# A two-layer decoder trunk on eight cores: the spatial bias from one row, scaled rows in other buffers, and the order of the first loads

## The chip, the cores and the metric

The kernel runs on all eight cores of one Trainium2 chip. Each core computes one of the eight sequences of the batch and shares no data with the others. The metric is device microseconds of the slowest core in one execution. The engines of a core are called PE (matrix products), ACT (activation functions), DVE (vector arithmetic), POOL (a second, general engine) and SP (which here only issues DMAs). Each runs its own list of instructions in order, and they wait for each other by semaphores.

## The reference

Two layers with a residual stream x of 2048 tokens by 1024 columns per core, then a last norm. Layer A (mixer 0) and layer B (mixer 1), cut to what matters:

```
h = rms_norm(x, w)
# layer A: gMLP over chunks of 128 positions
u, v, g = split(h @ w_in, 3)
u = gelu(u);  v = layer_norm(gelu(v), ln_w, ln_b)
s = einsum('gts,bnsgc->bntgc', tril(w_s), v) + b_s.T[None, None, :, :, None]
x = x + (u * s * silu(g)) @ w_out
# layer B: convolution of width 4, gated linear recurrence
xb, g = split(rms_norm(x, w) @ w_in, 2)
xc = conv(xb);  r = sigmoid(xc @ gate_a + ..);  i = sigmoid(xc @ gate_x + ..)
a = exp(-8 * r * softplus(-lam));  h_t = a * h_(t-1) + sqrt(1 - a * a) * i * xc
x = x + (h_t * silu(g)) @ w_out
```

The change touches b_s, the spatial bias of layer A (8 groups of 128 values, the same for all channels of a group), the rms_norm of layer B, and the first loads of x and of the weights of v.

## The kernel before

The tokens are worked in four blocks of 512 (tb or s, 0 to 3), each of four tiles of 128 rows (j). Time is laid out by hand in slots: 40 slots for layer A of block s, and layer B of block s - 1 is interleaved with layer A of block s. All engine programs run over the same slots. In slots 0 to 15 of a block PE makes the V units: eight matmuls of 128x512 with bf16 operands, one unit for each of four weight chunks (vw0 to vw3 in the first two blocks, stg after) and four row tiles. In slots 16 to 31 come the units of U and G and the spatial products S, in 32 to 39 the output units of A.

**The norm.** For each row tile ACT squares and sums (norm_sq, L1080), DVE forms the mean (norm_ms), POOL raises it to the power -0.5 (norm_rstd, L713), and ACT multiplies the rows by it (norm_scale, L1094). PE turns the tile with the identity (transposes, L868: eight f32 matmuls of 128x128), and DVE copies it to hTA or hTB (norm_evac, L1290). In layer A of block 0 the scaled rows go to xs0, in B of block 3 to xs3. In layer B of blocks 0 to 2 they are written over their source: `scaled` returns `rows`, a view of xa. Since xa holds the residual x1, which SP spills to DRAM in four parts (spill, semaphores d_sp) after layer A's last additions, norm_scale of B waits for all four:

```
elif kind == "B":
    for t in range(4):
        w.wait_ge(d_sp[t], 16 * (tb + 1))
```

The four tiles of B are scaled by ACT in slots 3, 3, 6 and 6 of the next block, among the gelus of V. PE transposes them after V unit 5 (one tile) and after V unit 6 (three). SP waits, before it loads anything new into xa, until PE has transposed B's tile 3.

**The spatial bias.** S is taken out by DVE with biasT, which combines the column sums of the masked w_s (times ln_b) with b_s. In slot 8 of block 0 (RS_SLOT) PE multiplies wcT_f by a matrix of ones (RS, L992, two f32 products of 128x512), which leaves the sums on all partitions in two banks. In slot 9 DVE builds biasT (L1383, 16 instructions) from these banks and from bs_b, and signals s_bias. bs_b has b_s on every partition; one DMA of SP reads the same 4 KB for each of 128 partitions (L624), behind the DMA of w_s (L623).

**The banks.** PE's results rotate through seven banks of the accumulator, ps1 to ps7, in the order of `psum_units`; the next user of a bank waits until the last has been taken out. RS is taken out at s_bias.

**The first loads.** SP issues tile 0 of x, the parameters, tiles 1 and 2, waits for tile 1 to land, and issues tile 3. POOL issues vw0 and vw1, then computes the four powers of block 0's norm, each when its mean is there, then issues vw2, vw3 and four chunks stg. The weights are f32 in DRAM and bf16 on the core; all of POOL's loads are in one queue.

## Time and profile before

| | us |
|---|---|
| Median of 3 runs | 850.53 |
| The runs | 850.52, 852.58, 850.53 |
| Profiled execution, its own time | 854.99 |
| Its span, slowest core (core 2) | 853.4 |
| Spans of the eight cores | 842.3 to 853.4 |
| PE busy (core 2) | 775.4, 91% |
| DVE, ACT, POOL busy | 566.2, 479.1, 369.0 |

The profile is one execution, recorded on each core. A timeline row has its start, its length, the engine, the line, the operation, output and inputs, the number of instructions, and in brackets how long the engine had been idle and on what it waited. A wait has a total, a count and the longest. A landing is the time from the issue of a DMA to its last byte. Some matmul records are missing in it.

### The profile page before, as it was taken

How to read it: one execution, taken by the hardware profiler on the slowest of the kernel's cores; microseconds unless marked ns; L12 is line 12 of the kernel's file. 1: busy time of each engine (PE TensorE's matmuls, PEld its weight loads, DVE VectorE, ACT ScalarE, POOL GpSimd, SP SyncE). 2: the span in 40 equal slices, each digit the busy share in tenths (PEclk: the TensorE clock that was granted, in tenths of full speed). 3: DMA queues.
4: the chain of work that ended last, by engine and by line, in shares of the span. 5: the costliest groups of instructions: out<-in, count | busy, mean ns of one | idle time of the engine just before them, and what ended most of it. 6: DMA issues, size and time to landing. Idle time of an engine off the chain costs nothing.

```text
span 853.4 us, 14814 instructions; the slowest of 8 cores (842.3 to 853.4 us)
## 1 busy us (share of the span) xinstructions
PE 775.4 (91%) x4638; PEld 458.6 (54%) x4708; DVE 566.2 (66%) x855; ACT 479.1 (56%) x744; POOL 369.0 (43%) x357
## 2 busy tenths in 40 slices
PE   3999889898998999899998999899999899898793
PEld 1544469443444477466543468565644457764472
DVE  1376542367678773456699685365779794679987
ACT  4333430555767764345765974537477766378852
POOL 3205431104566654103565665302475654325572
PEclk9999999999999999899999999999999999999997
DMA  9999999998479799698979789977988882900004
GB/s 174 182 154 172 198 155 184 175 162 114 69 132 184 112 168 181 124 180 114 152 119 210 139 141 179 174 175 116 136 120 164 181 157 68 148 2 1 2 26 173
DMA packets 100012, 117.69 MB, mean 138 GB/s; under 512 B 2400, under 2 KB 94432, under 8 KB 99936
## 3 DMA queue, kind: packets, MB, share of 16 engines
q0 software_dynamic: 78816, 79.43, 66.6%
q1 hardware_dynamic: 21120, 37.30, 13.9%
q8 instruction: 40, 0.66, 0.3%
q14 instruction: 36, 0.29, 0.1%
HBM read 181.48 MB, written 14.68 MB: 230 GB/s over the span
## 4 chain that ended last, share of the span: by engine, by line
PE 58%; DVE 18%; issue 9%; DMA 9%; ACT 4%; POOL 1%; DVEq 1%; ACTq 0%; POOLq 0%; SPq 0%
PE ps L916 13%; PE ps L894 11%; PE ps L883 9%; PE ps L941 7%; PE ps L963 6%; PE ps L933 5%; DVE XC L1453 5%; DMA x<-xa 4%; PE ps L868 3%; DMA stg<-a_pk 3%; PE ps L975 3%; DVE THI L1511 2%; DVE GU L1411 2%; DVE TH L1407 2%; DMA vw<-a_pk 2%
## 5 line engine op out<-in xcount | busy, mean ns | idle before, releaser
L894 PE MATMUL ps<-hTA,stg 128*128 128x512 bf16 x1002 | 230.8, 381 | 10.0 <-DVE TH L1407 5.4
L894 PEld LDWEIGHTS ps<-hTA,stg 128*128 128x128 bf16 x1024 | 98.7, 98 | 125.2 <-issue 15.1
L789 POOL TENSOR_TENSOR vn<-TH,GU 128x512 bf16<-128x512 f32 x64 | 86.4, 1350 | 127.0 <-DVE TH L1418 126.9
L916 PE MATMUL ps<-stg,vn 128*128 128x256 bf16 x1024 | 117.2, 275 | 2.3 <-POOL vn L789 2.3
L1453 DVE SCALAR_TENSOR_TENSOR XC<-ps,par_sb,XC 128x511 f32<-128x511 f32 x144 | 107.8, 748 | 15.9 <-DVE XC L1453 0.9
L916 PEld LDWEIGHTS ps<-stg,vn 128*128 128x128 bf16 x1024 | 100.5, 98 | 17.0 <-issue 2.8
L933 PE MATMUL ps<-hTB,winB 128*128 128x512 bf16 x364 | 87.5, 379 | 7.2 <-DVE XC L1453 4.7
L941 PE MATMUL ps<-hTB,winB 128*128 128x512 bf16 x377 | 88.3, 382 | 0.4
L697 POOL DMA_DIRECT2D stg<-a_pk x56 | 52.2, 935 | 78.9 <-PE ps L883 38.1
L804 POOL TENSOR_TENSOR AQ<-AT 128x512 f32<-128x512 f32 x42 | 48.6, 1173 | 65.2 <-ACT AT L1115 65.2
L1374 DVE BATCH_NORM_STATS2 stats<-vn 128x6 f32<-128x512 bf16 x64 | 42.4, 685 | 51.2 <-ACT vn L1143 51.1
L1407 DVE SCALAR_TENSOR_TENSOR TH<-TH,ps 128x512 f32<-128x512 f32 x64 | 43.5, 680 | 47.4 <-ACT TH L1154 47.4
L1151 ACT ACTIVATE GU<-ps 128x512 f32<-128x512 f32 x64 | 38.1, 596 | 54.0 <-PE ps L894 30.8
L1143 ACT ACTIVATE vn<-ps 128x512 bf16<-128x512 f32 x64 | 37.2, 593 | 55.5 <-PE ps L883 55.3
L1080 ACT ACTIVATE junk<-xa 128x1024 bf16<-128x1024 f32 x28 | 29.5, 1055 | 65.3 <-DVE xa L1501 50.5
L963 PE MATMUL ps<-stg,yTB 128*128 128x256 bf16 x576 | 66.1, 273 | 0.0
L883 PE MATMUL ps<-vw,hTA 128*128 128x512 bf16 x250 | 59.7, 395 | 4.6 <-DMA vw<-a_pk 4.2
L963 PEld LDWEIGHTS ps<-stg,yTB 128*128 128x128 bf16 x576 | 56.3, 98 | 10.6
L1511 DVE TENSOR_TENSOR_SCAN THI<-AT,hstate,THI 128x512 f32<-128x512 f32 x44 | 60.7, 1413 | 1.1 <-POOL THI L772 0.9
L941 PEld LDWEIGHTS ps<-hTB,winB 128*128 128x128 bf16 x384 | 37.5, 98 | 43.4 <-issue 0.8
L933 PEld LDWEIGHTS ps<-hTB,winB 128*128 128x128 bf16 x384 | 36.3, 98 | 45.2 <-issue 7.4
L1411 DVE SCALAR_TENSOR_TENSOR GU<-GU,TH 128x512 f32<-128x512 f32 x64 | 51.0, 798 | 11.1 <-DVE TH L1407 10.8
(127 smaller groups left out, 1191.3 us busy)
## 6 DMA issues: line engine op xcount, KB each, us to landing
stg<-a_pk POOLq DMA_DIRECT2D x56, 1024.0 KB, 13.9
xa<-x SPq DMA_DIRECT2D x32, 512.0 KB, 9.5
stg<-b_out POOLq DMA_DIRECT2D x12, 768.0 KB, 11.9
x<-xa SPq DMA_DIRECT2D x12, 512.0 KB, 10.5
winB<-b_in POOLq DMA_DIRECT2D x4, 1536.0 KB, 33.6
out<-xa SPq DMA_DIRECT2D x12, 512.0 KB, 7.4
vw<-a_pk POOLq DMA_DIRECT2D x4, 1024.0 KB, 20.3
xs<-x SPq DMA_DIRECT2D x4, 512.0 KB, 8.2
```

The lines of the kernel that those rows point to most:

```text
L697: e.dma_start(out=stg[n % 4][:, :].rearrange("p (r n) -> p r n", r=A_ROWS), in_=a_pk_d[p].rearrange("r p n -> p r n")).then_inc(d_stg[n % ...
L789: e.tensor_tensor(out=vn[:, :, cc * 128:(cc + 1) * 128], in0=TH[cc % 2][:, :].rearrange("p (j t) -> p j t", j=4), in1=GU[cc % 2][:, :].rea ...
L883: ins = e.matmul(b[:, :], lhsT=hTA[:, dk, j * 128:(j + 1) * 128], rhs=wt[:, dk, :], start=(dk == 0), stop=(dk == 7))
L894: ins = e.matmul(b[:, :], lhsT=wt[:, h, dk, n0:n0 + 128], rhs=hTA[:, dk, :], start=(dk == 0), stop=(dk == 7))
L916: ins = e.matmul(b[:, j2 * 256:(j2 + 1) * 256], lhsT=vn[:, j, cc * 128:(cc + 1) * 128], rhs=wt[:, cc, :], start=(cc == 0), stop=(cc == NCA ...
L933: ins = e.matmul(x_bank(m)[:, :], lhsT=win(c, dk, 0), rhs=hTB[:, dk, :], start=(dk == 0), stop=(dk == 7))
L941: ins = e.matmul(b[:, :], lhsT=win(c, dk, 1), rhs=hTB[:, dk, :], start=(dk == 0), stop=(dk == 7))
L963: ins = e.matmul(b[:, j2 * 256:(j2 + 1) * 256], lhsT=yTB[:, c, j * 128:(j + 1) * 128], rhs=wt[:, c, :], start=(c == 0), stop=(c == NCB - 1))
L1407: e.scalar_tensor_tensor(out=TH[cc % 2][:, :], in0=TH[cc % 2][:, :], scalar=1.0, in1=bank_of[("G", u)][:, :], op0=ALU.add, op1=ALU.mult).t ...
L1411: e.scalar_tensor_tensor(out=GU[cc % 2][:, :], in0=GU[cc % 2][:, :], scalar=0.5, in1=TH[cc % 2][:, :], op0=ALU.mult, op1=ALU.mult).then_in ...
L1453: ins = e.scalar_tensor_tensor(out=xc_buf(m)[:, sh:512], in0=x_bank(m)[:, 0:512 - sh], scalar=par[:, P_CW + t * 12 + c:P_CW + t * 12 + c + 1],
L1511: e.tensor_tensor_scan(out=thi_buf(m)[:, :], data0=at_buf(m)[:, :], data1=thi_buf(m)[:, :], initial=hstate[:, m % NCB:m % NCB + 1], op0=AL ...
```

## The change

Three parts, in one diff:

1. b_s is loaded as one row of 1024 values into bs_row (in the space of XC, behind ones_m). In slot 8, behind RS, PE multiplies it with a row of ones (BS, two f32 products on one partition), and ACT copies the two banks to bs_b. DVE waits for these copies in place of the DMA.
2. In layer B of blocks 0 to 2, and in none but these, the scaled rows go to xsB, which lies over AT, AQ and two of THI. norm_scale waits for s_T (block 0) or for the last y product of the token block before (s_y) instead of the spills. SP waits for the scaled rows (s_xs) and the spills before it loads into xa.
3. SP issues the four tiles of x at once, and POOL issues vw0 alone ahead of the powers, and vw1 to vw3 between and behind them.

```diff
@@ units of PSUM @@
             if s == 0 and k == RS_SLOT:
-                out += [("RS", 0), ("RS", 1)]
+                out += [("RS", 0), ("RS", 1), ("BS", 0), ("BS", 1)]
...
+    bs_row = Region(xc_at + 512).take("bs_row", [1, 1024], F32)
     xs0 = Region(at_at + 8192).take("xs0", [128, 4, D], F32)
+    xsB = Region(at_at).take("xsB", [128, 4, D], F32)
...
+        if kind == "BS":
+            return s_bs, i + 1
...
+        if kind == "B":
+            return xsB[:, j, :].rearrange("p (q n) -> p q n", q=4)
         return rows(kind, tb, j)
...
@@ SP @@
-        load("A", 0, 1)
-        load("A", 0, 2)
-        w.wait_ge(d_x[1], 16)
-        load("A", 0, 3)
+        for j in range(1, 4):
+            load("A", 0, j)
...
-        e.dma_start(out=bs_b[:, :, :].rearrange("p g t -> p (g t)"),
-                    in_=a_b_s_d.partition_broadcast(128)).then_inc(d_bs, 16)
+        e.dma_start(out=bs_row[:, :], in_=a_b_s_d).then_inc(d_bs, 16)
         for s in range(4):
             if s >= 1:
-                transposed("B", s - 1, 3)
+                w.wait_ge(s_xs, norm_q("B", s - 1) + 4)
+                for q in range(4):
+                    w.wait_ge(d_sp[q], 16 * s)
...
@@ PE @@
+                    w.wait_ge(d_bs, 16)
+                    for half in range(2):
+                        b = bank(("BS", half))
+                        e.matmul(b[:, :], lhsT=ones_m[0:1, :], rhs=bs_row[:, half * 512:(half + 1) * 512],
+                                 start=True, stop=True).then_inc(s_bb, 1)
...
@@ ACT, norm_scale @@
+            elif kind == "B" and tb:
+                w.wait_ge(s_y, NCB * tb)
             elif kind == "B":
-                for t in range(4):
-                    w.wait_ge(d_sp[t], 16 * (tb + 1))
+                w.wait_ge(s_T, 2 * norm_q("A", 1) + 8)
...
@@ ACT, slot 8 @@
+                if s == 0 and k == RS_SLOT:
+                    for half in range(2):
+                        w.wait_ge(s_bb, half + 1)
+                        e.activation(out=bs_b[:, half * 4:(half + 1) * 4, :],
+                                     in_=bank_of[("BS", half)][:, :].rearrange("p (g t) -> p g t", g=4),
+                                     func=AF.Copy).then_inc(s_bs, 1)
...
@@ DVE, slot 9 @@
-                    w.wait_ge(d_bs, 16)
+                    w.wait_ge(s_bs, 2)
```

**PE, the units after RS.** The names are bank<-stationary and moving operand; vw2 and vw3 carry the third and fourth weight chunk. Before, behind the two products of RS in ps4 and ps5:

```order
L883 MATMUL ps6<-vw2_108,hTA_54 128x512 [waits s_vg]
L883 MATMUL ps6<-vw2_108,hTA_54 128x512 x7
L883 MATMUL ps7<-vw2_108,hTA_54 128x512 [waits s_vg]
L883 MATMUL ps7<-vw2_108,hTA_54 128x512 x7
L883 MATMUL ps1<-vw2_108,hTA_54 128x512 [waits s_vg]
L883 MATMUL ps1<-vw2_108,hTA_54 128x512 x7
L883 MATMUL ps2<-vw3_109,hTA_54 128x512 [waits d_vw3,s_vg]
L883 MATMUL ps2<-vw3_109,hTA_54 128x512 x7
L883 MATMUL ps3<-vw3_109,hTA_54 128x512 [waits s_vg]
L883 MATMUL ps3<-vw3_109,hTA_54 128x512 x7
L883 MATMUL ps4<-vw3_109,hTA_54 128x512 [waits s_bias]
L883 MATMUL ps4<-vw3_109,hTA_54 128x512 x7
```

Now, from the two products of RS on:

```order
L1001 MATMUL ps4<-wcT_f_102,ones_m_107 128x512 [waits s_const,s_mask,s_vg]
L1001 MATMUL ps5<-wcT_f_102,ones_m_107 128x512 [waits s_vg]
L1007 MATMUL ps6<-bs_row_104,ones_m_107 128x512 [waits d_bs,s_vg]
L1007 MATMUL ps7<-bs_row_104,ones_m_107 128x512 [waits s_vg]
L892 MATMUL ps1<-vw2_110,hTA_54 128x512 [waits s_vg]
L892 MATMUL ps1<-vw2_110,hTA_54 128x512 x7
L892 MATMUL ps2<-vw2_110,hTA_54 128x512 [waits s_vg]
L892 MATMUL ps2<-vw2_110,hTA_54 128x512 x7
L892 MATMUL ps3<-vw2_110,hTA_54 128x512 [waits s_vg]
L892 MATMUL ps3<-vw2_110,hTA_54 128x512 x7
L892 MATMUL ps4<-vw3_111,hTA_54 128x512 [waits d_vw3,s_bias]
L892 MATMUL ps4<-vw3_111,hTA_54 128x512 x7
```

The unit that waits for s_bias is now the fourth behind RS and BS, the thirteenth of the block, where it was the sixth behind RS, the fifteenth.

**ACT, the scaling of layer B's rows among the gelus of V, block 0.** Before:

```order
L1080 ACTIVATE junk,ss<-xa 128x1024 [waits s_sq]
L1143 ACTIVATE vn<-ps 128x512 [waits s_V] x2
L1094 ACTIVATE xa<-xa,rstd 128x1024 [waits s_rs,d_sp0,d_sp1,d_sp2,d_sp3]
L1094 ACTIVATE xa<-xa,rstd 128x1024
L1143 ACTIVATE vn<-ps 128x512 [waits s_V] x3
L1094 ACTIVATE xa<-xa,rstd 128x1024
L1094 ACTIVATE xa<-xa,rstd 128x1024 [waits s_sq]
```

Now:

```order
L1094 ACTIVATE junk,ss<-xa 128x1024 [waits s_sq]
L1158 ACTIVATE vn<-ps 128x512 [waits s_V] x2
L1109 ACTIVATE xsB<-xa,rstd 128x1024 [waits s_rs,s_T]
L1109 ACTIVATE xsB<-xa,rstd 128x1024
L1158 ACTIVATE vn<-ps 128x512 [waits s_V] x3
L1109 ACTIVATE xsB<-xa,rstd 128x1024
L1109 ACTIVATE xsB<-xa,rstd 128x1024 [waits s_sq]
```

The places in the list are the same; the target and the wait are others.

**POOL, the first loads and powers.** Before:

```order
L701 DMA vw_106<-a_pk 128x8x512
L701 DMA vw_107<-a_pk 128x8x512
L713 TENSOR_TENSOR rstd<-ms,neg_half 128x1 x4
L701 DMA vw_108<-a_pk 128x8x512
L701 DMA vw_109<-a_pk 128x8x512
L697 DMA stg_49<-a_pk 128x8x512
```

Now:

```order
L708 DMA vw_108<-a_pk 128x8x512
L720 TENSOR_TENSOR rstd<-ms,neg_half 128x1
L708 DMA vw_109<-a_pk 128x8x512
L720 TENSOR_TENSOR rstd<-ms,neg_half 128x1 x2
L708 DMA vw_110<-a_pk 128x8x512
L720 TENSOR_TENSOR rstd<-ms,neg_half 128x1
L708 DMA vw_111<-a_pk 128x8x512
L704 DMA stg_49<-a_pk 128x8x512
```

The second weight load has moved behind the first power, the third behind the third.

## Rows read from the trace of the kernel before

**Rows 1.** Spans of the cores: us, mean granted clock of PE.
```profile
core 2: 853.4 us, clock 0.982
core 5: 848.9 us, clock 0.981
```

**Rows 2.** Waits of PE, core 2: waiter <- releaser: us, times, longest.
```profile
PE ps L868 <- ACT xa L1094: 8.8, 3, 3.9
PE ps L894 <- DMA stg<-a_pk: 3.0, 1, 3.0
```

**Rows 3.** Waits of PE, core 5.
```profile
PE ps L868 <- ACT xa L1094: 7.4, 3, 3.0
PE ps L894 <- DMA stg<-a_pk: 0.5, 1, 0.5
```

**Rows 4.** Timeline, core 2, layer B's norm, block 0.
```profile
150.51 10.31 PE L883 MATMUL ps<-vw,hTA 128*128 128x512 bf16 x47
...
155.63 1.03 POOL L713 TENSOR_TENSOR rstd<-ms,neg_half 128x4 f32<-128x4 f32 x1 [3.75 <-DVE ms L1275]
...
162.01 2.19 ACT L1094 ACTIVATE xa<-xa,rstd 128x1024 f32<-128x1024 f32 x2 [5.68 <-DMA x<-xa]
163.41 1.06 PE L868 MATMUL ps<-ident,xa 128*128 128x128 f32 x8 [2.59 <-ACT xa L1094]
...
167.68 2.83 PE L868 MATMUL ps<-ident,xa 128*128 128x128 f32 x24
...
170.34 1.89 PE L883 MATMUL ps<-vw,hTA 128*128 128x512 bf16 x8
```

**Rows 5.** Windows: from:to, us, busy (count) of each engine, PE's clock, DMA share, GB/s.
```profile
164.70:167.70 3.00, 3.00 (x8) 1.16 (x8) 2.92 (x5) 3.00 (x4) 0.00 (x0) 0.50 1.09 159
```

**Rows 6.** Timeline, core 2, layer B's norm, block 1.
```profile
332.69 1.26 POOL L736 TENSOR_TENSOR yTB<-THI,TG 128x512 bf16<-128x512 f32 x1
...
335.26 10.31 PE L883 MATMUL ps<-stg,hTA 128*128 128x512 bf16 x47
...
341.67 1.03 POOL L713 TENSOR_TENSOR rstd<-ms,neg_half 128x4 f32<-128x4 f32 x1 [5.03 <-DVE ms L1275]
...
349.45 1.94 PE L868 MATMUL ps<-ident,xa 128*128 128x128 f32 x8 [3.88 <-ACT xa L1094]
...
357.66 0.59 PE L883 MATMUL ps<-stg,hTA 128*128 128x512 bf16 x2
```

**Rows 7.** Timeline, core 2, layer B's norm, block 2.
```profile
539.13 10.31 PE L883 MATMUL ps<-stg,hTA 128*128 128x512 bf16 x47
...
557.27 5.34 PE L883 MATMUL ps<-stg,hTA 128*128 128x512 bf16 x23
```

**Rows 8.** Timeline, core 2, RS and the bias, block 0.
```profile
38.78 1.88 PE L992 MATMUL ps<-wcT_f,ones_m 128*128 128x512 f32 x4
...
40.49 12.25 PE L883 MATMUL ps<-vw,hTA 128*128 128x512 bf16 x55
...
44.69 4.22 DVE L1383 SCALAR_TENSOR_TENSOR biasT<-ps,par_sb,bs_b 128x128 f32<-128x128 f32 x16
...
52.58 0.59 PE L894 MATMUL ps<-hTA,stg 128*128 128x512 bf16 x2
```

**Rows 9.** Timeline of PE, core 2, where a weight chunk is late.
```profile
107.58 3.61 PE L894 MATMUL ps<-hTA,stg 128*128 128x512 bf16 x15 [3.01 <-DMA stg<-a_pk]
```

**Rows 10.** Timeline and one window (columns as in rows 5), core 2, start.
```profile
18.72 3.57 PE L883 MATMUL ps<-vw,hTA 128*128 128x512 bf16 x8 [4.15 <-DMA vw<-a_pk]
...
10.00:15.00 5.00, 2.50 (x11) 1.72 (x9) 1.44 (x3) 2.19 (x3) 1.01 (x2) 1.00 1.12 197
```

**Rows 11.** Instructions of the tile bs_b: issue of its DMA, and its landing.
```profile
L624 SPq DMA_DIRECT2D bs_b<-a_b_s x1: 562/562/562, 26.7 to 26.7; - x1
...
DMA to landing us min/median/max: 12.3/12.3/12.3
```

**Rows 12.** DMA issues from 359 to 361.5 us: count, KB, us to landing.
```profile
stg<-a_pk POOLq DMA_DIRECT2D x1, 1024.0 KB, 15.9
```

More of the change, by code:

```diff
@@ L273, in build_program @@
     a_w_s_d = din("a_w_s", [128, 8, 128])
-    a_b_s_d = din("a_b_s", [1024])
+    a_b_s_d = din("a_b_s", [1, 1024])
     b_in_d = din("b_in", [4, IN_ROWS, 128, 6144 // IN_ROWS])
@@ L398, in build_program @@
     s_rb = sem("s_rb")
+    s_bb = sem("s_bb")
+    s_bs = sem("s_bs")
     s_wc = sem("s_wc")
@@ L538, in columns @@
             return xs0[:, j, dk * 128:(dk + 1) * 128]
-        if kind == "B" and tb > 0:
-            return xa[:, dk // 2, j * 256 + dk % 2 * 128:j * 256 + dk % 2 * 128 + 128]
+        if kind == "B":
+            return xsB[:, j, dk * 128:(dk + 1) * 128]
         return xa[:, 1 + j, dk * 128:(dk + 1) * 128]
@@ L744, in pool_program @@
                         channel_multiplier=1).then_inc(s_const, 1)
-        for i in range(2):
-            load_vw(i)
+        load_vw(0)
         w.wait_ge(s_const, 2)
-        for j in range(4):
-            norm_rstd("A", 0, j, 1)
-        for i in range(2, 4):
-            load_vw(i)
+        norm_rstd("A", 0, 0, 1)
+        load_vw(1)
+        norm_rstd("A", 0, 1, 1)
+        norm_rstd("A", 0, 2, 1)
+        load_vw(2)
+        norm_rstd("A", 0, 3, 1)
+        load_vw(3)
         for n in range(4):
@@ L1614 @@
         "a_w_s": np.ascontiguousarray(w["a_w_s"][0].transpose(2, 0, 1)),
-        "a_b_s": np.ascontiguousarray(w["a_b_s"][0].reshape(-1)),
+        "a_b_s": np.ascontiguousarray(w["a_b_s"][0].reshape(1, -1)),
         "b_in": in_rows(b_in, IN_ROWS),
```

## The prediction

> **What bounds the kernel now.** I read the spans of the cores first, then the waits of the tensor engine (PE), then the timeline around each long one. The profiled execution took 855.0 us, of which 853.4 are the span of core 2 [rows 1]; 1.6 us lie around it. PE is the bound: outside a few places it works without a gap, one product unit of eight 128x512 matmuls after the other. Six such units take 10.31 us (row of 150.51 in [rows 4]), so 1.72 us each. What shortens the kernel is therefore a gap of PE closed, or PE work taken away, and nothing else. Two gaps matter here. PE waits three times, 8.8 us in all, for the scaled rows of layer B (norm_scale of B), and once, 3.0 us, for a weight chunk [rows 2]. The other cores have the same gaps in other sizes: core 5, whose span is 848.9 us, waits 7.4 us and 0.5 us [rows 3].
>
> **Part 1, layer B's scaled rows in idle buffers.** Before, ScalarE (ACT) scales the rows of xa in place, so it must wait until the four spills of xa to x1 have landed. In block 0 the factors are ready when POOL's power ends at 155.63 + 1.03 = 156.7, and ACT has nothing else to do, but it starts only at 162.0, idle 5.68 us behind the spill; PE has run out of units at 150.51 + 10.31 = 160.8 and gets its first transpose at 163.4 [rows 4]. The change writes the scaled rows to xsB, over AT, AQ and THI, and waits for s_T (layer A's transposes, which PE did before these units) or s_y instead. ACT would start at 156.7 and have two tiles by 159.0, before PE asks at 160.8. The other two tiles stand behind one gelu, whose unit ends at 160.8: about 161.8 to 164.1, while PE's second transpose group starts at 163.4 and needs a tile that is long there.
>
> The gap costs more than its wait. In the stretch right behind it PE's granted clock is 0.50 [rows 5], the lower of its two levels, 1.2 GHz, after an idle time of 2.59 us, and the unit there takes twice its time. So I count the whole stretch from "PE runs out" to "PE is through the four transpose groups and the unit between them". Undisturbed it is 0.89 for the first group, 1.72 for the unit, 2.66 for the other three (the step from 167.68 to 170.34 in [rows 4], three groups): 5.27 us.
> - Block 0: 170.34 - 160.82 = 9.52, so 4.25 us too long.
> - Block 1: 335.26 + 10.31 = 345.57 to 357.66 is 12.09, so 6.82 too long [rows 6].
> - Block 2: 539.13 + 10.31 = 549.44 to 557.27 is 7.83, so 2.56 too long [rows 7].
>
> Sum: 13.6 us. What is late next? In block 1 the factors are there at 341.67 + 1.03 = 342.7. The new wait, s_y, is for the last y product of the token block before, which POOL ends at 332.69 + 1.26 = 334.0 [rows 6]: 8.7 us before it is wanted. SyncE (SP) now waits for s_xs and the spills where it waited for the transposes; ACT's scaling ends ahead of the transposes, so the loads queued behind it (x1's rows, the next x) go out no later. The last token block (B, 3) used other buffers already and gains nothing.
>
> **Part 2, the bias row and two matmuls.** Removed is a DMA of 128 copies of a row (512 KB), which took 12.3 us to land [rows 11], in a stretch in which the weight queue is the only supplier of PE. Added are two f32 matmuls 128x512 from one row, two copies by ACT, and a 4 KB DMA. No row shows a matmul on one partition. Its nearest is the pair for RS with 128 partitions: from 38.78 to the next unit at 40.49, 1.71 us for two [rows 8]. The other bound is the pair at the price of a bf16 matmul (a unit's 1.72 / 8 = 0.22 each), 0.4. I take 1.7, since type and columns are those of the RS pair. The Trainium skill ("FP8 and Floating Point Precision") lets a true FP32 product pass the array four times, and "TensorE: Matmul & The Clock Gate", section Back-to-back issue gap, prices a pass by its columns, not its rows; by both one row of partitions saves nothing, and the pair stands at the upper end, not at 0.4. The trace has 0.86 us for one 128-row f32 matmul, four times its bf16 one; it has none on one row.
>
> That is not the whole cost. The order of the banks moves. All products share seven banks in turn; BS takes two more, so bank ps4, which holds RS until biasT is built (s_bias), comes round to the thirteenth unit instead of the fifteenth. Before, biasT ends at 44.69 + 4.22 = 48.9 and unit 15 starts about then: no gap. After: unit 10 starts at 40.49 + 1.7 = 42.2, three units later it is 47.35, where unit 13 wants ps4. VectorE (DVE) makes the bn_stats of unit 10 ahead of biasT, so biasT moves by the same 1.7: it ends at 50.6. PE waits 3.3 us, then does four units, 6.9, and starts the U and G products at 57.5 instead of 52.58: **+5.0 us**. ACT's two copies (some 0.6 each) lie in the time of unit 10 and cost nothing. The 3.3 us wait can also take the clock down. Idle times of 2.59 and 3.88 us in this trace did [rows 4 to 6], one of 3.0 us (before 107.58, [rows 9]: 15 matmuls in 3.61) didn't; the price would be up to 2.7 us (block 1's 6.82 less its idle 3.88, rounded down for its second group). I take nothing and keep the 2.7 for the range.
>
> PE being 5.0 later and the queue 512 KB lighter, the one wait for a weight chunk, 3.0 us at 104.5 [rows 9], has no cause left: chunks are asked for when PE frees a buffer, but by then a backlog of the queue has drained by 5.0 plus the transfer removed. **-3.0 us.** Net of part 2: +2.0 (bounds: 1.7 - 3.0 = -1.3 if DVE were quick enough, +4.7 with the clock lost).
>
> **Part 3, x's row tiles at once, weights interleaved with the powers.** PE's first unit starts at 18.72 behind vw0, and behind no tile of x [rows 10]. The DMA engines are busy in that time (share 1.12, [rows 10]), and vw0 needs its own bytes plus four tiles in either order; vw1 stands behind vw0 in POOL's queue, so issuing it later frees nothing. POOL's loads of vw2 and vw3 go out earlier, but into a queue that is never empty. I take 0. Bounds: half a tile either way, about 1.5 us.
>
> **Sum.** Core 2: 853.4 - 13.6 + 2.0 = 841.8. Core 5: its gaps are 7.4/8.8 of core 2's, 11.4, and it has only 0.5 of chunk wait to win back: 848.9 - 11.4 + 4.5 = 842.0. So the cores draw together, and the profiled execution would be 842.0 + 1.6 = 843.6 where it was 855.0. The median of the runs is 850.5, 4.5 below the profiled time, which is what core 5 alone would give (848.9 + 1.6). Taking the full 11.4 off the median gives 839.1, core 5's account 843.6; I say **842.0**.
>
> **The rivals.**
> - *Only the waits go (847).* ACT or DVE is late behind the earlier transposes, or the head loses its clock: 8.8 us gained, 5.0 lost, nothing else: 850.5 - 3.8 = 846.7. For it: in block 0 tiles 3 and 4 are ready only 1 to 2 us ahead of use. Against: nothing else of ACT or DVE is queued there once the gelus are done.
> - *Weights become the wait (849).* The chunk for block 1's last V units took 15.9 us to land [rows 12]. If its landing stood still while PE came 6.8 us earlier, up to these 6.8 would be given back at that chunk: 842.0 + 6.8 = 848.8. Against: POOL issues it on PE's progress, so it moves with PE, and x1's rows, which share its way, now go ahead of it.
> - *Slower: the bias row is late.* PE stands before BS until the row has landed; DVE and all later units stand behind. The row is queued behind a_w_s on SP's queue. Each us past 40.5 costs one on top of 842.0: it decides from a landing at 49 on (850.5), and at 53 gives 854.5. Against: the full 512 KB, issued at 26.7 with 12.3 us to land, was there at 39.0 [rows 11].
> - *The head is free.* DVE's chain or the banks are kinder than I think and vw0 gains a little: 850.5 - 13.6 - 1.5 = 835.4.
>
> **Chances.** Forecast 0.64, only the waits 0.16, weights 0.06, slower or nothing won 0.06, head free 0.08. The range 835.0 to 848.5 holds the forecast with its bounds (+2.7 and the 4.5 between the two accounts) the free head and most of the first two rivals. A measurement of this kernel can tell about 0.3% from no change: faster (below 848.0) 0.86, same 0.09, slower 0.05.
>
> **What would show it.** Right: no wait of PE's transposes for B's scaled rows, its clock at 1.00 there; a new PE gap of about 3 us near 47 whose releaser is biasT; U and G starting near 57.5; no wait for a chunk near 104; first unit still near 18.7. Wrong: a start of the first unit off by over 1 us, no gap near 47, the B gaps still there behind POOL's y product, or PE waiting for stg at the late V units.

## The result and the profile after

| | before | after |
|---|---|---|
| Median | 850.53 us | 843.91 us |
| Ratio of the two, 95% interval | | 0.9923 [0.9905, 0.9941] |
| Profiled execution | 855.0 us | 842.9 us |
| Its span, slowest core | 853.4 (core 2) | 841.3 (core 5) |
| Span of core 2 / of core 5 | 853.4 / 848.9 | 840.6 / 841.3 |

The changed kernel is 0.8% faster, 6.6 us by the medians: inside the range, 1.9 us above the forecast of 842.0. The medians here count every execution; the ratios, and the means over the cores further down, leave out those in a slower state, in which the cores of one die or of both show a lower granted clock. A profile is one execution: the one of before took 4.5 us more than its kernel's median, the one of after 1.0 us less. The line numbers below are those of the changed kernel: transposes L877, V units L892, U and G L903, RS L1001, BS L1007, norm_scale L1109, the bias's copy L1163, biasT L1404.

The waits of PE on core 5, after (engine, product and line, what it waits for: us in total, times, longest), the view of [rows 2] and [rows 3]:

```profile
PE ps L877 <- ACT xs L1109: 12.6, 3, 8.6
...
PE ps L892 <- DMA vw<-a_pk: 3.3, 1, 3.3
PE ps L892 <- DVE biasT L1404: 2.9, 1, 2.9
...
PE ps L903 <- DMA stg<-a_pk: 0.5, 1, 0.5
```

The group for layer B's scaled rows (7.4 us on this core before) is no longer there. One group is new: a single wait of 2.9 us for biasT. It has the same size on all eight cores. The wait for a chunk of U and G weights is 0.5 us here, 0.6 on cores 1 and 7, and nothing on the others. Before, it was 3.0 on core 2, 1.7 to 2.4 on cores 0, 6 and 7, and 0 to 0.7 on the rest.

**Layer B's norm, block 0**, timeline of core 5 (start, us, engine, line, operation, count, idle time before it and what ended it), against [rows 4]:

```profile
152.83 10.52 PE L892 MATMUL ps<-vw,hTA 128*128 128x512 bf16 x48
...
158.17 1.03 POOL L720 TENSOR_TENSOR rstd<-ms,neg_half 128x4 f32<-128x4 f32 x1 [3.76 <-DVE ms L1296]
...
159.35 2.19 ACT L1109 ACTIVATE xsB<-xa,rstd 128x1024 f32<-128x1024 f32 x2 [0.48 <-POOL rstd L720]
...
163.19 1.04 PE L877 MATMUL ps<-ident,xsB 128*128 128x128 f32 x8
...
164.06 1.89 PE L892 MATMUL ps<-vw,hTA 128*128 128x512 bf16 x8
...
165.79 2.78 PE L877 MATMUL ps<-ident,xsB 128*128 128x128 f32 x24
168.41 3.62 PE L892 MATMUL ps<-vw,hTA 128*128 128x512 bf16 x16
```

ACT starts 0.15 us behind the power's end (158.17 + 1.03 = 159.20), not 5.3 us behind it. Its two tiles are there at 161.5; PE asks at 163.2 and goes on without a gap. From the end of the V units to the next pair of units are 168.41 - 163.19 = 5.22 us. The same stretch in blocks 1 and 2, with the six units before it lasting 10.36 again:

```profile
333.15 10.52 PE L892 MATMUL ps<-stg,hTA 128*128 128x512 bf16 x48
...
348.73 3.62 PE L892 MATMUL ps<-stg,hTA 128*128 128x512 bf16 x16
...
529.63 10.52 PE L892 MATMUL ps<-stg,hTA 128*128 128x512 bf16 x48
...
545.21 5.34 PE L892 MATMUL ps<-stg,hTA 128*128 128x512 bf16 x24
```

348.73 - 333.15 - 10.36 = 5.22 and 545.21 - 529.63 - 10.36 = 5.22: the floor of 5.27 us that the prediction worked out is reached in all three.

**The bias, block 0**, timeline of core 5, against [rows 8]:

```profile
38.60 1.88 PE L1001 MATMUL ps<-wcT_f,ones_m 128*128 128x512 f32 x4
...
40.41 1.98 PE L1007 MATMUL ps<-bs_row,ones_m 1*128 1x512 f32 x4
41.92 1.16 ACT L1163 ACTIVATE bs_b<-ps 128x512 f32<-128x512 f32 x2 [2.46 <-PE ps L1007]
...
45.02 0.69 DVE L1395 BATCH_NORM_STATS2 stats<-vn 128x6 f32<-128x512 bf16 x1 [4.25 <-ACT vn L1158]
45.63 0.68 DVE L1399 CAST wcT<-wcT_f 128x1024 bf16<-128x1024 f32 x1
...
46.23 4.22 DVE L1404 SCALAR_TENSOR_TENSOR biasT<-ps,par_sb,bs_b 128x128 f32<-128x128 f32 x16
...
50.59 8.75 PE L892 MATMUL ps<-vw,hTA 128*128 128x512 bf16 x32 [2.91 <-DVE biasT L1404]
59.18 1.03 PE L903 MATMUL ps<-hTA,stg 128*128 128x512 bf16 x4
```

The BS pair takes 1.9 us (40.41 to 42.33, where the next V unit starts). Three V units later, at 47.7, PE stands until biasT is done at 50.45. And the four units behind the wait take 59.18 - 50.59 = 8.59 us, where four units take 6.9. Windows of core 5 (from:to, length, busy time of PE, PEld, DVE, ACT and POOL with counts, granted clock, DMA share, GB/s):

```profile
42.30:47.60 5.30, 5.30 (x25) 2.27 (x24) 2.58 (x8) 1.98 (x4) 0.00 (x0) 1.00 1.15 157
50.60:53.50 2.90, 2.90 (x9) 1.17 (x10) 1.04 (x2) 0.00 (x0) 0.00 (x0) 0.61 1.14 178
53.50:56.50 3.00, 3.00 (x13) 1.21 (x12) 0.69 (x1) 1.11 (x2) 0.00 (x0) 0.81 1.19 169
163.20:168.40 5.20, 5.20 (x41) 4.29 (x40) 4.01 (x8) 3.20 (x4) 0.00 (x0) 1.00 1.10 145
```

The clock was full before the wait, 0.61 of it behind (the lower level, 1.2 GHz, is 0.50), and 1.00 again in the stretch of layer B's transposes, where [rows 5] had 0.50.

**Where core 2 gained.** Against before, its first V unit 0.7 later (18.72 to 19.40); U and G 6.7 later (52.58 to 59.30); the V product of block 1 1.8 later (150.51 to 152.29); behind layer B's transposes of block 0 2.5 earlier, behind those of block 1 9.5, behind those of block 2 12.7, and at the end 12.8. Between 59 and 150 us it won 4.9, not the 3.0 of the chunk wait alone. The rest is in these two rows, the same instructions of PE, of the kernel before first:

```profile
119.70 3.56 PE L916 MATMUL ps<-stg,vn 128*128 128x256 bf16 x17 [2.09 <-POOL vn L789]
```

```profile
111.24 3.61 PE L903 MATMUL ps<-hTA,stg 128*128 128x512 bf16 x16
...
123.36 2.02 PE L925 MATMUL ps<-stg,vn 128*128 128x256 bf16 x17 [2.09 <-POOL vn L798]
```

Both stand behind an idle time of 2.09 us; before, it was followed by 3.56 us for 17 matmuls, now by 2.02. So in these two profiles 1.7 us of lower clock, which the prediction had not seen, went together with the chunk wait 12 us ahead. That the one follows from the other is not shown, and two other profiles speak against it. In a second profile of the changed kernel (set 2 below) the row is slow on core 7, which has no chunk wait ahead of it; and in the kernel with the bias part undone (below) it is fast on core 7, 12 us behind a chunk wait of 2.78 us:

```profile
123.67 3.56 PE L925 MATMUL ps<-stg,vn 128*128 128x256 bf16 x16 [2.09 <-POOL vn L798]
```

```profile
120.30 2.02 PE L926 MATMUL ps<-stg,vn 128*128 128x256 bf16 x17 [2.09 <-POOL vn L799]
```

### The profile page after: what moved, and what is told of

Read it like the earlier page. It is cut to its first block, busy times and chain, and to the rows that moved or that the text cites. A ratio compares the mean times of both kernels' runs of the same rounds, so it can differ in the third digit from the quotient of the medians.

```text
span 841.3 us, 14883 instructions; the slowest of 8 cores (837.0 to 841.3 us)
## 1 busy us (share of the span) xinstructions
PE 776.8 (92%) x4712; PEld 456.3 (54%) x4712; DVE 567.1 (67%) x855; ACT 480.3 (57%) x746; POOL 368.8 (44%) x357
## 4 chain that ended last, share of the span: by engine, by line
PE 61%; DVE 18%; issue 8%; DMA 6%; ACT 4%; POOL 1%; DVEq 1%; ACTq 0%; POOLq 0%; SPq 0%
PE ps L925 13%; PE ps L892 12%; PE ps L903 10%; PE ps L950 7%; PE ps L972 6%; PE ps L942 5%; DVE XC L1474 5%; PE ps L877 3%; DMA stg<-a_pk 3%; PE ps L984 2%; DVE GU L1432 2%; DVE THI L1532 2%; DMA vw<-a_pk 2%; DVE TH L1428 2%; DVE xa L1343 2%
## 5 line engine op out<-in xcount | busy, mean ns | idle before, releaser
L903 PE MATMUL ps<-hTA,stg 128*128 128x512 bf16 x1024 | 232.5, 380 | 6.3 <-DVE TH L1428 5.4
L903 PEld LDWEIGHTS ps<-hTA,stg 128*128 128x128 bf16 x1024 | 98.5, 98 | 122.8 <-issue 12.7
L942 PE MATMUL ps<-hTB,winB 128*128 128x512 bf16 x384 | 90.7, 379 | 5.7 <-DVE XC L1474 4.5
L950 PE MATMUL ps<-hTB,winB 128*128 128x512 bf16 x384 | 89.5, 384 | 0.0
L892 PE MATMUL ps<-vw,hTA 128*128 128x512 bf16 x256 | 60.6, 395 | 6.2 <-DMA vw<-a_pk 3.3
## 6 DMA issues: line engine op xcount, KB each, us to landing
xa<-x SPq DMA_DIRECT2D x32, 512.0 KB, 10.5
```

What stands on the lines that cost most here:

```text
L892: ins = e.matmul(b[:, :], lhsT=hTA[:, dk, j * 128:(j + 1) * 128], rhs=wt[:, dk, :], start=(dk == 0), stop=(dk == 7))
L903: ins = e.matmul(b[:, :], lhsT=wt[:, h, dk, n0:n0 + 128], rhs=hTA[:, dk, :], start=(dk == 0), stop=(dk == 7))
L942: ins = e.matmul(x_bank(m)[:, :], lhsT=win(c, dk, 0), rhs=hTB[:, dk, :], start=(dk == 0), stop=(dk == 7))
L950: ins = e.matmul(b[:, :], lhsT=win(c, dk, 1), rhs=hTB[:, dk, :], start=(dk == 0), stop=(dk == 7))
```

## The experiments

Each kernel was timed in turns with the kernel before on the same chip. The sets ran on different chips: the kernel before took 855.9 us in set 1, 850.6 in set 2, 851.6 in set 3 and 852.0 in set 4, with mean spans of its cores of 848.5, 844.2, 845.4 and 845.9. The median is that of the slowest core; the last column is the mean over all eight cores. The changed kernel had been expected at a ratio of 0.9905 to 0.9941 in set 2, as in its own result.

| Kernel | Set | Median us | Ratio to before, 95% | Mean span of the cores, us |
|---|---|---|---|---|
| bias part undone | 1 | 843.7 | 0.9861 [0.9835, 0.9887] | 838.3 |
| scaled rows part undone | 1 | 858.1 | 1.0038 [1.0020, 1.0055] | 852.7 |
| loads part undone | 1 | 845.9 | 0.9889 [0.9864, 0.9915] | 841.2 |
| BS ahead of RS | 1 | 842.4 | 0.9847 [0.9820, 0.9874] | 837.6 |
| changed kernel | 2 | 844.3 | 0.9932 [0.9911, 0.9953] | 840.2 |
| BS ahead of RS, again | 2 | 840.6 | 0.9883 [0.9863, 0.9903] | 836.5 |
| own buffer, with the wait | 2 | 856.2 | 1.0069 [1.0052, 1.0087] | 850.5 |
| scaled rows part alone | 2 | 840.1 | 0.9885 [0.9864, 0.9905] | 834.6 |
| BS in the head | 3 | 839.4 | 0.9861 [0.9839, 0.9883] | 834.9 |
| scaled rows part alone, again | 3 | 840.9 | 0.9869 [0.9848, 0.9890] | 834.8 |
| BS between x's transposes | 4 | 838.9 | 0.9846 [0.9823, 0.9870] | 834.2 |
| BS in the head, again | 4 | 839.8 | 0.9858 [0.9838, 0.9878] | 834.8 |

BS ahead of RS stands at 842.4 in set 1 and 840.6 in set 2 with the same code. To put set 1's kernels beside the changed kernel, which is in set 2 only, I take 1.9 us off them. That is a rough estimate: between the same two chips the kernel before moved by 5.3 us, so across these sets a difference of under some 3 us is not shown, and ratios to before do not carry over either (the same code stands at 0.9847 and 0.9883). What counts below are comparisons within a set.

### The scaled rows: buffer or wait

Undone, so that layer B's rows are scaled in place behind the spills, with the bias and the loads as changed:

```diff
             elif kind == "B" and tb:
-                w.wait_ge(s_y, NCB * tb)
-            elif kind == "B":
-                w.wait_ge(s_T, 2 * norm_q("A", 1) + 8)
+            elif kind == "B":
+                for t in range(4):
+                    w.wait_ge(d_sp[t], 16 * (tb + 1))
...
-        if kind == "B":
-            return xsB[:, j, dk * 128:(dk + 1) * 128]
+        if kind == "B" and tb > 0:
+            return xa[:, dk // 2, j * 256 + dk % 2 * 128:j * 256 + dk % 2 * 128 + 128]
...
```

> The changed kernel with layer B's rows scaled in place again, behind the spills; bias row and loads as changed. My theory: all of the gain is here. The three gaps of PE come back, with the lower clock behind those over about 2.5 us: 11 to 13.6 us more than the changed kernel's 843.9, so 855 to 857 us, slower than the kernel before by 5 us. The rival, that the other two parts gain as well: 850 us or less.

Measured 858.1 us, slower than the kernel before. Expected were 855 to 857 with the changed kernel at 843.9; on this chip it is 12.2 us slower than the kernel with the loads part undone, which has the own buffer and the old order of loads (845.9). On core 2 PE waits for the scaled rows again, in the view of waits:

```profile
PE ps L873 <- ACT xa L1104: 9.4, 3, 4.1
```

The second kernel keeps the own buffer and adds the old wait alone, on the same chip as the changed kernel:

```diff
             elif kind == "B" and tb:
                 w.wait_ge(s_y, NCB * tb)
+                for t in range(4):
+                    w.wait_ge(d_sp[t], 16 * (tb + 1))
             elif kind == "B":
                 w.wait_ge(s_T, 2 * norm_q("A", 1) + 8)
+                for t in range(4):
+                    w.wait_ge(d_sp[t], 16)
```

> The changed kernel with layer B's scaled rows in their own buffer, but ScalarE waits for x's four spills before it scales, as before. It tells the wait from the buffer. Theory (the wait is what costs): 11 to 14 us slower than the changed kernel, the same as the kernel with the scaling in place (1.0038 of the kernel before), and TensorE waits 2.5 to 4 us for the scaled rows at the head of layer B in each of the three blocks, most of it with a lower granted clock in the V products on both sides. Rival (the buffer itself matters, the reads and writes in place or x's rows held until the transposes are done): it stays within 3 us of the changed kernel, with no wait of TensorE at the head of layer B.

Measured 856.2 us against 844.3 of the changed kernel: 11.9 us slower. Timeline of its core 5, block 0:

```profile
158.25 1.03 POOL L720 TENSOR_TENSOR rstd<-ms,neg_half 128x4 f32<-128x4 f32 x1 [3.76 <-DVE ms L1300]
164.59 2.19 ACT L1113 ACTIVATE xsB<-xa,rstd 128x1024 f32<-128x1024 f32 x2 [5.65 <-DMA x<-xa]
...
165.99 1.57 PE L877 MATMUL ps<-ident,xsB 128*128 128x128 f32 x8 [2.56 <-ACT xsB L1113]
167.35 3.11 PE L892 MATMUL ps<-vw,hTA 128*128 128x512 bf16 x8
```

The own buffer is there and gains nothing; ACT idles 5.65 us behind the spills, PE 2.56, and the unit behind takes 3.11 us for 1.89. The three stretches on this core are 9.65, 11.76 and 6.59 us long, 12.3 over three times 5.22. So the wait for the spills is the whole cost, and the buffer is only what allows it to go. The ratio to before was expected at the 1.0038 of the kernel that scales in place; it is 1.0069, with intervals that just touch, on another chip. By the 1.9 us across sets the two would agree within 0.1 us.

### The parts alone

The bias part undone (the broadcast DMA of 512 KB, no BS, no copies; scaled rows and loads as changed):

```diff
-                out += [("RS", 0), ("RS", 1), ("BS", 0), ("BS", 1)]
+                out += [("RS", 0), ("RS", 1)]
...
-        e.dma_start(out=bs_row[:, :], in_=a_b_s_d).then_inc(d_bs, 16)
+        e.dma_start(out=bs_b[:, :, :].rearrange("p g t -> p (g t)"),
+                    in_=a_b_s_d.partition_broadcast(128)).then_inc(d_bs, 16)
```

> The changed kernel with its bias part undone: b_s is broadcast by a DMA again, no BS products, the banks as before; xsB and the new order of loads stay. My theory: the bias part costs PE 1.9 us of products, a gap of 2.9 us before the thirteenth unit and about 1.7 us at the lower clock behind it, 6.6 us in all, and gives back only the wait for a late weight chunk (0.5 to 3.0 us by core). So this kernel is 4 to 5 us faster than the changed one: about 839.5 us, U and G starting near 52.6 in place of 59.2, no wait for biasT, and a wait for a weight chunk near 104 of 1 to 3 us on some cores. The rival, that the 512 KB less in the DMA engines is what the change lives on: no faster than the changed kernel, 844 us or above, with a longer chunk wait.

Measured 843.7. The expectation of 4 to 5 us faster than the changed kernel missed: by the estimate across sets it is 2.5 us (841.8 against 844.3), and on its own chip it is 2.2 us faster than the kernel that differs from the changed one only in its loads (845.9, below). The gain in the block is there. From the first V unit to the first U product are 32.7 to 34.3 us over the eight cores, against 39.0 to 40.3 in the changed kernel's profile, 6.0 less on the mean. Part of it is given back to the weights: on seven of eight cores PE waits 1.8 to 3.1 us in all for chunks of U and G, and on cores 2 and 3 the sixteen products behind the wait (2.21 and 2.69 us) take 5.1 us for 3.45. Core 5:

```profile
107.00 3.61 PE L904 MATMUL ps<-hTA,stg 128*128 128x512 bf16 x16 [2.07 <-DMA stg<-a_pk]
```

The loads part undone:

```diff
-        for j in range(1, 4):
-            load("A", 0, j)
+        load("A", 0, 1)
+        load("A", 0, 2)
+        w.wait_ge(d_x[1], 16)
+        load("A", 0, 3)
...
-        load_vw(0)
+        for i in range(2):
+            load_vw(i)
...
```

> The changed kernel with the old order of the first loads (x's tile 3 behind tile 1, vw0 and vw1 together, vw2 and vw3 behind the four powers). My theory: PE's first unit stands behind vw0, which lands at 18.5 to 19 in either order: 843.9 us within 1 us, first unit at 18.7 to 19. The rival, that the loads help: 845.5 us or more, the first unit later by the difference.

Measured 845.9; less 1.9, 844.0, against 844.3. Taken by itself 845.9 would fit the rival, so the comparison within the sets decides: this kernel is 3.4 us slower than the one with BS ahead of RS on its chip (842.4), the changed kernel 3.8 us slower than the same code on its own (844.3 against 840.6). The loads make no difference that shows. The first V unit starts at 18.6 to 19.4 us over the cores, in the changed kernel at 18.3 to 19.4.

The scaled rows part alone, on the kernel before (bias and loads as before):

```diff
+    xsB = Region(at_at).take("xsB", [128, 4, D], F32)
...
-        if kind == "B" and tb > 0:
-            return xa[:, dk // 2, j * 256 + dk % 2 * 128:j * 256 + dk % 2 * 128 + 128]
+        if kind == "B":
+            return xsB[:, j, dk * 128:(dk + 1) * 128]
...
+            elif kind == "B" and tb:
+                w.wait_ge(s_y, NCB * tb)
             elif kind == "B":
-                for t in range(4):
-                    w.wait_ge(d_sp[t], 16 * (tb + 1))
+                w.wait_ge(s_T, 2 * norm_q("A", 1) + 8)
...
```

> The kernel before with only layer B's scaled rows moved to the idle buffer; bias load and load order as before. Theory: the whole gain comes from this part, 11.4 to 13.6 us less the chunk wait that an earlier start may bring, so 0.984 to 0.988 of the kernel before (842 to 846 us if that takes 855.9), equal to the variant that undoes the bias part (0.9861) within 2 us, and 2 to 4 us faster than the changed kernel. Rival: the three parts work only together (the earlier loads feed the earlier start), and it gains less than 8 us (ratio over 0.990).

Measured 840.1 against 850.6 before and 844.3 with all three parts. One part gives 10.5 us, and the other two together take 4.3 of it back; on the mean of the cores they take 5.6 (840.2 against 834.6). The loads part does move what it moves. ACT's square of x's last tile, core 5, in this kernel and then in the changed one:

```profile
16.48 1.06 ACT L1090 ACTIVATE junk<-xa 128x1024 bf16<-128x1024 f32 x1 [3.44 <-DMA xa<-x]
...
19.10 3.57 PE L893 MATMUL ps<-vw,hTA 128*128 128x512 bf16 x8 [3.98 <-DMA vw<-a_pk]
```

```profile
14.51 1.06 ACT L1094 ACTIVATE junk<-xa 128x1024 bf16<-128x1024 f32 x1 [1.05 <-DMA xa<-x]
...
18.84 3.57 PE L892 MATMUL ps<-vw,hTA 128*128 128x512 bf16 x8 [3.29 <-DMA vw<-a_pk]
```

The tile is there 2 us earlier and the first unit starts behind vw0 in either case. A second timing, on another chip:

> The kernel before with only layer B's scaled rows in the idle buffer, a second time, beside the kernel with the bias's products in the head. Theory: 0.9885 of the kernel before again (0.9864 to 0.9905), 1 to 3 us slower than the other kernel of this call, because it has waits of 0.8 to 1.3 us for weight chunks on most cores. Rival: the two end together within 1 us.

It gave 840.9, ratio 0.9869, on the fast side of the expected interval. The kernel beside it was 1.6 us faster by the medians, but the means over the cores are 834.8 here and 834.9 there, so the two are not told apart. In this profile five cores wait for chunks of U and G, and four of them longer than the 0.8 to 1.3 us expected: 1.5, 1.8, 1.9 and 3.1. The size of these waits changes from one profile of the same code to the next.

### The bank of the row sums

The BS products and their banks ahead of those of RS, nothing else:

```diff
-                out += [("RS", 0), ("RS", 1), ("BS", 0), ("BS", 1)]
+                out += [("BS", 0), ("BS", 1), ("RS", 0), ("RS", 1)]
```

> The changed kernel with one thing moved: the two BS products and their banks ahead of the two RS products. RS then holds ps6 and ps7, which come round to the fifteenth and sixteenth unit, near 50.8 us, when biasT (ends near 50.5) is done. My theory, that the gap is one of bank rotation: no wait of PE for biasT, clock at full speed, U and G start near 54.5, the chunk wait near 106 is 0.5 to 2 us; 3 to 4.5 us faster than the changed kernel, about 840 us. The rival, that ACT's copies or DVE's late bias are the cause whatever the banks: the same gap at another unit, and 843 to 844 us.

> The bias's products and banks ahead of the row sums' (the kernel that stood at 0.9847 of the kernel before), a second time beside the changed kernel. Theory: 34.7 to 36.0 us from the first unit of the V product to the first product of U/G, against 39.0 to 40.3, so 4.4 us earlier there; up to 2.4 us of it is given back in waits for weight chunks between 100 and 115 us, so the end is 2 to 4 us earlier than the changed kernel's (ratio between the two 0.995 to 0.998). Rival: the waits for chunks take back all of it, and both end together within 1 us.

In set 1 it took 842.4 us where about 840 had been expected, on the slower chip; it is the fastest of its set. In set 2 it took 840.6 us against 844.3, 3.8 less, with no run of either in the other's span of times. Timeline of core 5, set 1:

```profile
37.85 1.98 PE L1001 MATMUL ps<-bs_row,ones_m 1*128 1x512 f32 x4
39.76 1.98 PE L1006 MATMUL ps<-wcT_f,ones_m 128*128 128x512 f32 x4
41.58 12.25 PE L892 MATMUL ps<-vw,hTA 128*128 128x512 bf16 x56
53.67 7.07 PE L903 MATMUL ps<-hTA,stg 128*128 128x512 bf16 x32
```

The seven units behind run through in 12.1 us. No core waits for biasT, in either set, and the products are all still there: the 2.9 us wait and the slow units behind it came from the order of the banks, not from the work added. From the first V unit to U and G are 34.8 to 36.0 us in set 2 (changed kernel, same set: 39.8 to 40.7), 4.7 less on the mean. It is not free: the scaled rows part alone has 32.9 to 33.6 there, 2.2 less on the mean, which is the time of the pair and a little more. Some of the gain meets late chunks: 1.7 us on core 4, 0.6 on core 1, 0.4 on core 6.

### BS where PE waits anyway

PE waits 2.9 to 4.6 us for vw0. The row's DMA goes out behind the parameters, the ones are written early, BS stands ahead of the first V unit and takes its two banks there, and ACT copies them out behind the scaling of x:

```diff
-    out = [("T", q, h) for q in range(2) for h in range(2)]
+    out = [("T", q, h) for q in range(2) for h in range(2)] + [("BS", 0), ("BS", 1)]
...
         for j in range(2):
             transposes("A", 0, j)
+        w.wait_ge(s_const, 3)
+        w.wait_ge(d_bs, 16)
+        for half in range(2):
+            b = bank(("BS", half))
+            e.matmul(b[:, :], lhsT=ones_m[0:1, :], rhs=bs_row[:, half * 512:(half + 1) * 512],
+                     start=True, stop=True).then_inc(s_bb, 1)
...
```

> The changed kernel with the bias's row loaded right behind the parameters, the ones written early, and its two products ahead of the first block unit of the V product, where TensorE waits 3 to 4.5 us for the first V weights; their banks are taken there too, and ScalarE copies them out behind x's scaling. Theory: the products hide in that wait, no bank that the row sums hold comes round early, so the wait for the transposed bias is gone and the bias costs nothing: 32.5 to 33.9 us from the first unit of the V product to the first product of U/G (changed 39.8 to 40.7, products ahead of the row sums 34.8 to 36.0, scaled rows alone 32.9 to 33.6), first unit at 18.3 to 19.3 as before. End 1.5 to 2 us ahead of the kernel with the products ahead of the row sums (0.9883), about 0.986 of the kernel before, less up to 2.4 us of waits for weight chunks near 105 us. Rival: an earlier U/G only meets the chunks, and the time is that of the scaled rows alone (0.9885) within 1 us.

Measured 839.4 us, 0.9861, where about 0.986 was expected. The scaled rows part alone, on the same chip, stands at 0.9869, 0.7 us off by the ratios, so theory and rival (the same time within 1 us) can't be told apart. Timeline of core 2:

```profile
14.80 1.94 PE L877 MATMUL ps<-ident,xs 128*128 128x128 f32 x8 [4.38 <-ACT xs L1110]
16.67 3.78 PE L995 MATMUL ps<-bs_row,ones_m 1*128 1x512 f32 x4
20.38 3.59 PE L892 MATMUL ps<-vw,hTA 128*128 128x512 bf16 x8
```

The wait for biasT is gone and the step to U and G is 32.5 to 33.6 us, as forecast, but the first unit is late: 20.2 to 21.4 us on the eight cores instead of 18.3 to 19.3. At the lower clock the pair takes 3.7 us, and it began only when x's second tile had been turned. So it hid only in part, though the later start does not show in the end. PE's longer wait is the one ahead, for that second tile (4.38 us), so the last version puts the pair between the two tiles' transposes:

```diff
-    out = [("T", q, h) for q in range(2) for h in range(2)] + [("BS", 0), ("BS", 1)]
+    out = [("T", 0, 0), ("T", 0, 1), ("BS", 0), ("BS", 1), ("T", 1, 0), ("T", 1, 1)]
...
```

> As the kernel with the bias's products in the head, but between the transposes of x's first and second tile: there TensorE waits 3 to 4.4 us for the second scaled tile in the trace of that kernel, while ahead of the first V unit the two products took 3.78 us of it at the lower clock and moved that unit from 18.3 to 19.3 us to 20.2 to 21.4. Theory: the products now lie wholly in a wait, the first V unit is back at 18.3 to 19.5 us, the first product of U/G at 51.0 to 52.5 (there 52.9 to 54.9), and the end 0 to 2 us earlier than with the products ahead of the first V unit (0.9861), since an earlier U/G meets the weight chunks. Rival: the row has not landed at 10.5 us or the lower clock stretches the products over the wait, and the first V unit stays behind 20 us.

> The kernel with the bias's products ahead of the first V unit a second time, beside the one with them between the transposes. Theory: 0.9861 of the kernel before (0.9839 to 0.9883), first V unit at 20.2 to 21.4 us.

Timeline of core 4, the slowest:

```profile
10.28 3.78 PE L994 MATMUL ps<-bs_row,ones_m 1*128 1x512 f32 x4
15.79 1.94 PE L877 MATMUL ps<-ident,xs 128*128 128x128 f32 x8 [1.74 <-ACT xs L1110]
19.12 3.57 PE L892 MATMUL ps<-vw,hTA 128*128 128x512 bf16 x8 [1.38 <-DMA vw<-a_pk]
```

The pair now runs ahead of two waits (1.74 us for x's second tile, 1.38 for vw0), and the first unit is at 19.0 to 19.6 us. U and G start at 51.9 to 53.2, where the expectation said 51.0 to 52.5. It took 838.9 us, the other 839.8: 0.9 us apart with intervals that overlap, so the two can't be told apart. On four cores PE waits 0.8 to 1.9 us for chunks again, which takes back part of the earlier start. Against the kernel before, 0.9846 is the lowest ratio of sets 2 to 4; the changed kernel, on another chip, stood at 0.9932 [0.9911, 0.9953].

## Why the prediction was right, and where it missed

**Part 1 was right in mechanism and size.** The forecast was 13.6 us on core 2 and 11.4 on core 5. On core 2 the three stretches gave 4.25, 6.8 and 2.6 (the differences of start times above: 1.8 late becomes 2.5 early, 2.7 becomes 9.5, 10.2 becomes 12.7). On core 5 they gave 12.8, as before they lasted 10.0, 11.3 and 7.2 us and now 5.22 each; scaling by the waits (7.4/8.8) was 1.4 too low, since what the stretch costs beyond its wait doesn't shrink with it (12.8 - 7.4 = 5.4 us on core 5, 13.6 - 8.8 = 4.8 on core 2). Restoring the wait alone costs 11.9 us and the part alone wins 10.5, so this term is shown by its own runs. The clock behind the gap came back as assumed. The rivals "only the waits go" and "weights become the wait" fell: nothing waits at the head of layer B, and no V unit waits for a chunk in the changed kernel's first profile.

**Part 2 was right in mechanism and too small.** Bank ps4 came round to unit 13, and biasT ended at 50.45 on core 5 for the 50.6 of the forecast. The gap was forecast at 3.3 us and is 2.9, as unit 13 came due later, at 47.7 and not 47.35; since biasT ends the wait, the time of the three units ahead of it changes only the length of the gap. The term that was mis-sized is the price of the clock behind that wait: "I take nothing and keep the 2.7 for the range". It is 8.59 - 6.9 = 1.7 us on core 5, 1.4 to 1.7 on the eight cores, and with it U and G start at 59.2 and not at 57.5. The trace of before had three idle times on which to decide (2.59 and 3.88 with the fall, 3.0 without), and I went by the one that spoke for nothing. On the pair the row that was missing is there now: one partition costs what 128 do, 1.9 us (40.41 to 42.33) against 1.8 for RS (38.60 to 40.41). By the rule of the Trainium skill ("FP8 and Floating Point Precision" on true FP32, "TensorE: Matmul & The Clock Gate", section Back-to-back issue gap, on columns) the pair stood at the upper end of its bounds, and the trace agrees.

**The chunk wait** went on core 2, as forecast: 3.0 us, with 1.7 us of lower clock that was not in the sum and came or went without such a wait elsewhere. So that core 2's two clock errors cancel, and its span came out at 840.6 for a forecast of 841.8, is luck. Over the whole kernel the part's sum was +2.0 (+5.0 - 3.0). Set 2 has it with the loads part, which is worth nothing that shows: 4.3 us (844.3 against 840.1). From the first V unit to U and G the cores take 40.2 us on the mean with both parts and 33.3 with the scaled rows alone, so the +5.0 is 6.9, the clock above all. Of these 6.9 the mean of the cores gets 1.3 back behind it (its span grows by 5.6) and the median, which is the slowest core's, 2.6. So the slowest core lies nearer the mean in the changed kernel. That the waits for chunks, which fall on some cores more than on others, make this difference is likely and not shown.

**From cores to the median.** The step that put the forecast at 842.0 was a middle taken between two accounts: 839.1 (the slowest core's gain of 11.4, 853.4 to 842.0, off the median) and 843.6 (core 5's). The account of core 5 gave the span within 0.7 us (842.0 against 841.3), but by errors that cancel. Part 1 gave this core 1.4 us more than its account said. The bias part cost it more: from RS to U and G 20.6 us for the 13.8 of before (54.24 - 40.44), 6.8 in place of 5.0. And a wait that the account had left out went, 1.26 us for a V chunk in block 0, in the kernel before:

```profile
38.71 1.89 PE L883 MATMUL ps<-vw,hTA 128*128 128x512 bf16 x8 [1.26 <-DMA vw<-a_pk]
```

That 843.6 lies 0.3 us from the median of 843.91 is luck too, as it was the sum for the profiled execution, which took 842.9. What the runs do show is that 839.1 had to be too low: between the two profiles core 2 won 12.8 us, core 5 7.6, the median 6.6.

**Part 3** was right at 0: x's last tile comes 2 us earlier and nothing wants it, as the run without the part shows. The slower rival (the row late) didn't show: BS starts right behind RS. "The head is free" was wrong for this kernel: the banks are not kinder than the forecast had them. With the bank order mended the kernels of sets 2 to 4 take 838.9 to 840.6.

The parts show that the change is worth its first part only. With the bank order mended the bias part costs the median nothing that shows (840.6 against 840.1 for the scaled rows alone, in set 2), yet the mean of the cores is 1.9 us longer (836.5 against 834.6), the time of the pair. With the pair in the head the means are equal (834.9 and 834.8, set 3). In set 1, where only the bias part differs, the mended kernel and the one with the broadcast DMA can't be told apart (842.4 and 843.7, means 837.6 and 838.3). What is open is why undoing the bias part won only some 2.5 us where the scaled rows part alone, which differs from that kernel by the loads alone, stands 4.3 below the changed kernel. The first had chunk waits of 1.8 to 3.1 us on seven cores, the second of 0.3 to 1.3 on five in one profile and of 1.2 to 3.1 on five in the other. The two never ran on one chip, so no run isolated the loads' part in that, and the estimate across sets is too coarse for the 1.7 us between them.

## What to carry to other kernels

Before scaling or normalising in place, ask what else reads the old values: here a spill to DRAM held ACT for 5.3 us in a block, and an idle buffer as the target was worth 10.5 us over three blocks. When products are added to a rotation of banks, count which bank each later product now gets and how long its last user holds it; swapping two pairs in the order was worth 3.8 us at no work saved. Take the cores one by one: the median follows the slowest core, and in set 2 the changed kernel won 6.2 us there and 4.0 on the mean of the cores. And price a wait with the slower units behind it.

## What was not expected of the hardware

- An f32 product with one partition of rows costs as much as one with 128: where both pairs stand side by side (37.85, 39.76 and 41.58 above), the steps are 1.9 us for one partition and 1.8 for 128.
- The same idle time, 2.09 us ahead of the same instructions, was followed by the lower clock in some profiles (3.56 us for 17 matmuls) and not in others (2.02), on different cores of the same code too: in the changed kernel on none of the cores in its first profile, on core 7 in its second. A wait for a chunk 12 us ahead does not decide it; what does is open.
- The 2.91 us behind biasT, though, brought it on every core: the four units behind it take 8.3 to 8.6 us on the eight cores instead of 6.9, in both profiles of the changed kernel and in the three variants that keep this wait. The wait of 3.01 us in [rows 9] was followed by full speed.
- At the head, a BS pair right ahead of the first V unit did not give that unit the full clock: behind a pair of 3.78 us, that unit still took 3.59 us for its 8 matmuls, as it did behind an idle time of 3.29 us (3.57).
